# Expert layer of a two-layer trunk: U and V rows fetched by one gather, coefficients made row by row

## The edit

U and V are laid side by side in one table of 8 KB rows (the concatenation is made outside the timed program). One gather brings both halves of a row into one ring of 8 buffers of 8 KB, which TensorE's product on the V half frees. ScalarE makes the coefficient of each step by itself: Gelu of one column, a multiplication with the softmax weight (which VectorE now normalises for a whole head beforehand), and the diagonal matrix, whose ring falls from 10 to 4. The transposed tokens are kept for two tiles instead of five, the transposes for a tile are made in the third head before it, and the order of the norms at the stage's start changes.

```diff
-        RING = 6
-        DRING = 10
+        RING = 8
+        DRING = 4
         LIVE = 6
-        AHEAD, QAHEAD = 2, 5
-        LAG = 24
+        AHEAD, QAHEAD = 2, 4
+        TURN_AT = PH - QAHEAD - 1
         NG = NT * PH
...
+            row_in = [sem(f"row_in{i}") for i in range(RING)]
...
+            table = A["p_uv"].rearrange("l e d -> (l e) d")
             with ExitStack() as st:
-                ub = sb(st, "ub", [P, RING, DM])
...
-                norm_scale, norm_shift = (vb[:, 2, :], gt[:, :]), (vb[:, 3, :], shift[:, :])
+                norm_scale, norm_shift = [[ring[:, s, o:o + DM] for s in (1, RING - 1)] for o in (0, DM)]
...
                     def _(pool):
-                        def gather(n, table, ring, in_, used):
+                        for n in range(PTOP * NG):
                             i, s = n // PTOP, n % PTOP
                             if s == 0:
                                 pool.wait_ge(x_idx, i + 1)
                             if n >= RING:
-                                pool.wait_ge(used, n - RING + 1)
-                            elif n == 0 and table is table_v:
+                                pool.wait_ge(x_vmm, n - RING + 1)
+                            elif n == 0:
                                 pool.wait_ge(x_kt, 4)
                                 pool.wait_ge(n_h, 1)
+                            elif n == RING - 1:
+                                pool.wait_ge(n_h, NT)
                             G.indirect_dma_start(ring[:, n % RING, :], None, table,
-                                                 bass.IndirectOffsetOnAxis(ap=idx[:, i % LIVE, s:s + 1], axis=0)).then_inc(in_[n % RING], 16)
-
-                        for n in range(PTOP * NG + LAG):
-                            if n < PTOP * NG:
-                                gather(n, table_u, ub, u_in, x_dot)
-                            if n >= LAG:
-                                gather(n - LAG, table_v, vb, v_in, x_vmm)
+                                                 bass.IndirectOffsetOnAxis(ap=idx[:, i % LIVE, s:s + 1], axis=0)).then_inc(row_in[n % RING], 16)
...
                         def dot_row(i, s):
                             t, b, n = i // PH, i % LIVE, PTOP * i + s
-                            dve.wait_ge(u_in[n % RING], 16 * (n // RING + 1))
-                            V.tensor_tensor_reduce(out=ub[:, n % RING, :], in0=ub[:, n % RING, :], in1=h2[:, t, :], scale=1.0, scalar=0.0,
+                            dve.wait_ge(row_in[n % RING], 16 * (n // RING + 1))
+                            V.tensor_tensor_reduce(out=ring[:, n % RING, 0:DM], in0=ring[:, n % RING, 0:DM], in1=h2[:, t, :], scale=1.0, scalar=0.0,
                                                    op0=ALU.mult, op1=ALU.add, accum_out=dot[:, b, s:s + 1]).then_inc(x_dot, 1)
 
-                        def coefs(i):
+                        def shares(i):
                             b = i % LIVE
                             dve.wait_ge(x_ex, i + 1)
                             link(V.reciprocal(nm[:, b, 2:3], nm[:, b, 1:2]))
-                            dve.wait_ge(x_gelu, i + 1)
-                            V.scalar_tensor_tensor(out=coef[:, b, :], in0=dot[:, b, :], scalar=nm[:, b, 2:3], in1=fv[:, b, :],
-                                                   op0=ALU.mult, op1=ALU.mult).then_inc(x_coef, 1)
+                            V.tensor_scalar(fv[:, b, :], fv[:, b, :], nm[:, b, 2:3], None, ALU.mult).then_inc(x_w, 1)
...
 
                         rstd(0, 1)
                         norm(0)
+                        rstd(1, NT)
                         for b in range(4):
                             dve.wait_ge(x_kt, b + 1)
                             V.tensor_copy(kT[:, 4 * b:4 * b + 4, :], v4(pb[b][:, :])).then_inc(x_ke, 1)
+                        norm(1)
                         dve.wait_ge(x_iota, 16)
-                        dve.wait_ge(n_h, 1)
                         whole(route(0))
-                        rstd(1, NT)
+                        norm(2)
+                        norm(3)
                         for i in range(NG):
                             pieces = route(i + AHEAD) if i + AHEAD < NG else iter(())
                             if i == 0:
                                 pieces = itertools.chain(route(1), pieces)
+                                dve.wait_ge(n_h, NT - 1)
                             for s in range(PTOP):
+                                if s == 0 and i % PH == 0:
+                                    dve.wait_ge(n_h, i // PH + 1)
                                 dot_row(i, s)
                                 if i == 0:
                                     next(pieces, None)
+                                    if s == 0:
+                                        shares(0)
+                                        norm(NT - 1)
+                                    if s == 10:
+                                        shares(1)
                                 if s >= 2:
                                     next(pieces, None)
-                                if s == 15 and 0 <= i < NT - 1:
-                                    norm(i + 1)
-                                    dve.wait_ge(n_h, i + 2)
-                                if s == 2 and i >= 1:
-                                    coefs(i - 1)
-                                if s == 8 and i >= PH + 2 and i % PH == 2:
+                                if s == 2 and 1 <= i < NG - 1:
+                                    shares(i + 1)
+                                if s == 8 and i >= PH and i % PH == 0:
                                     close(i // PH - 1)
                             whole(pieces)
-                        coefs(NG - 1)
                         V.tensor_scalar(lbase[:, :], lbase[:, :], float(NEXP), None, ALU.add).then_inc(x_base, 1)
                         close(NT - 1)
                         dve.wait_ge(x_base, 1)
...
-                        def gelu(i):
-                            act.wait_ge(x_dot, PTOP * (i + 1))
-                            S.activation(dot[:, i % LIVE, :], dot[:, i % LIVE, :], ACT.Gelu).then_inc(x_gelu, 1)
+                        def coef_row(i, s):
+                            b, n = i % LIVE, PTOP * i + s
+                            act.wait_ge(x_dot, n + 1)
+                            S.activation(dot[:, b, s:s + 1], dot[:, b, s:s + 1], ACT.Gelu).then_inc(x_gelu, 1)
+                            act.wait_ge(x_gelu, n + 1)
+                            if s == 0:
+                                act.wait_ge(x_w, i + 1)
+                            S.activation(coef[:, b, s:s + 1], dot[:, b, s:s + 1], ACT.Copy, scale=fv[:, b, s:s + 1]).then_inc(x_coef, 1)
+                            act.wait_ge(x_coef, n + 1)
+                            if n >= DRING:
+                                act.wait_ge(x_vmm, n - DRING + 1)
+                            S.activation(diag[:, n % DRING, :], ident[:, :], ACT.Copy, scale=coef[:, b, s:s + 1]).then_inc(x_diag, 1)
...
                         def norm_evac(t):
                             for j in range(2):
                                 act.wait_ge(n_tr, 2 * t + j + 1)
-                                S.activation(hT[:, 4 * j:4 * j + 4, t * P:(t + 1) * P], v4(pb[2 + j][:, :] if t else pb[4 + j][:, :]), ACT.Copy).then_inc(n_ev, 1)
+                                S.activation(hT[:, t % 2, 4 * j:4 * j + 4, :], v4(pb[2 * (t % 2) + j][:, :] if t else pb[4 + j][:, :]), ACT.Copy).then_inc(n_ev, 1)
...
-                            if first == 0:
-                                norm_evac(0)
-                                for i in range(2):
-                                    q_evac(i)
-                                    sc_evac(i)
-                        for i in range(2, QAHEAD):
+                        norm_evac(0)
+                        for i in range(QAHEAD):
                             q_evac(i)
                             sc_evac(i)
-                        for i in range(AHEAD):
-                            weights(i)
-                        gelu(0)
+                            if i == 0:
+                                weights(0)
                         for i in range(NG):
-                            act.wait_ge(x_coef, i + 1)
                             for s in range(PTOP):
-                                n = PTOP * i + s
-                                if n >= DRING:
-                                    act.wait_ge(x_vmm, n - DRING + 1)
-                                S.activation(diag[:, n % DRING, :], ident[:, :], ACT.Copy, scale=coef[:, i % LIVE, s:s + 1]).then_inc(x_diag, 1)
+                                coef_row(i, s)
                                 if s == 5 and i >= 1 and i - 1 + QAHEAD < NG:
                                     sc_evac(i - 1 + QAHEAD)
-                                if s == 10 and 0 <= i - 1 < NT - 1:
-                                    norm_evac(i)
-                            if i + 1 < NG:
```

(63 more changed lines are left out.)

## The computation

```python
def _peer(h, wq, keys, u, v):
    ...
        q = (xi @ wq).reshape(P_TOKBLOCK, P_HEADS, 2, P_DQ // 2)
        s = jnp.einsum('nhcd,hckd->nhck', q, keys).astype(F32)
        sv, si = lax.top_k(s, P_TOPK)
        ...
        fv, fi = lax.top_k(cand, P_TOPK)
        eidx = jnp.take_along_axis(cidx, fi, -1)
        gw = jax.nn.softmax(fv, -1)
        ue = jnp.take(u, eidx, axis=0)
        ve = jnp.take(v, eidx, axis=0)
        act = jax.nn.gelu(jnp.einsum('nd,nhkd->nhk', xi, ue).astype(F32), approximate=False)
        return jnp.einsum('nhk,nhkd->nd', gw * act, ve.astype(F32))
```

## The kernel as it stood

| | |
|---|---|
| time, median of 3 runs | 6194.45 us (6184.83 to 6211.83) |
| the profiled execution: its own time, its span | 6189.54 us, 6187.9 us |
| busy in the span: PE, DVE, ACT, POOL | 5143.1, 3376.1, 1400.2, 3261.6 us |
| TensorE clock granted, mean | 0.943 |
| gathers of U and of V | 1280 each, in both layers |
| median time from issue to landing, U and V gathers alike | 7.2 us |
| dot product (L1998), mean | 1225 ns |
| GpSimd's work for one gather (L1937), U and V | 1010 and 1006 ns |
| expert stage of the first layer | about 1341 to 3091 us |

### One profiled run, no edit

The page is one execution under the profiler, slowest core; times in us unless marked ns, Lnnn a source line. Parts: engine busy times, 40 slices in busy tenths (PEclk is TensorE's granted clock), DMA queues, the critical chain, the costliest instruction groups (busy, mean ns, idle before and its releaser), DMA issues. The chain is left out here.

```text
span 6187.9 us, 68929 instructions
## 1 busy us (share of the span) xinstructions
PE 5143.1 (83%) x24692; PEld 3509.2 (57%) x24692; DVE 3376.1 (55%) x7407; ACT 1400.2 (23%) x3148; POOL 3261.6 (53%) x3126
## 2 busy tenths in 40 slices
PE   6978898986888888887769788989768888887887
PEld 5767888973444444443357678889734444443432
DVE  3355552137666666666333655521476666666663
ACT  2132232121222212222122312421112222212221
POOL 2223420227777777777621234202277777777775
PEclk8888998998999999999978889989899999999999
DMA  4310012239999999999933100122499999999998
GB/s 144 123 44 8 1 42 65 77 128 341 409 405 404 401 405 407 402 404 383 354 134 117 44 8 1 42 65 79 137 361 409 407 406 400 403 407 372 407 404 345
DMA packets 505582, 1530.52 MB, mean 247 GB/s; under 512 B 56674, under 2 KB 153650, under 8 KB 502932
## 3 DMA queue, kind: packets, MB, share of 16 engines
q0 software_dynamic: 370112, 1343.53, 55.4%
q1 hardware_dynamic: 132468, 180.39, 8.8%
q10 hardware_dynamic: 2656, 2.11, 0.1%
HBM read 1520.75 MB, written 5.09 MB: 247 GB/s over the span
## 5 line engine op out<-in xcount | busy, mean ns | idle before, releaser
L2201 PE MATMUL pb<-vb,x_diags 128*128 128x512 f32 x5120 | 2494.2, 611 | 633.5 <-DMA vb<-in_p_v,x_idx 617.4
L1998 DVE CUSTOM_DVE_ANT_0 ub<-ub,h 128x1024 f32<-128x1024 f32 x1280 | 1567.6, 1225 | 1073.6 <-DMA ub<-in_p_u,x_idx 1063.2
L2201 PEld LDWEIGHTS pb<-vb,x_diags 128*128 128x128 f32 x5120 | 872.8, 189 | 1533.6 <-issue 1304.5
L1937 POOL DMA_INDIRECT ub<-in_p_u,x_idx x1280 | 1293.3, 1010 | 486.4 <-issue 362.5
L1937 POOL DMA_INDIRECT vb<-in_p_v,x_idx x1280 | 1288.0, 1006 | 412.0 <-issue 261.5
L2167 PEld LDWEIGHTS pb<-h2T,Wq 128*128 128x128 f32 x2560 | 459.7, 192 | 501.6 <-issue 499.6
L2121 ACT ACTIVATE x_diags<-identity,x_coefs 128x128 f32<-128x128 f32 x1280 | 415.8, 392 | 546.5 <-PE pb L2201 491.1
L2167 PE MATMUL pb<-h2T,Wq 128*128 128x128 f32 x2560 | 471.4, 276 | 1.4 <-ACT h2T L2095 1.4
L244 PE MATMUL pb<-e_Whi,hS_hi 128*128 128x256 f32 x1280 | 381.7, 298 | 38.3 <-DVE e_Wlo L1819 38.3
L245 PE MATMUL pb<-e_Wlo,hS_hi 128*128 128x256 f32 x1280 | 359.8, 281 | 0.0
L246 PE MATMUL pb<-e_Whi,hS_lo 128*128 128x256 f32 x1280 | 359.4, 281 | 0.0
(11 more groups left out here) (407 smaller groups left out, 8086.8 us busy)
## 6 DMA issues: line engine op xcount, KB each, us to landing
adaW<-in_ada_w SPq DMA_DIRECT2D x40, 1024.0 KB, 10.7
e_Wg<-in_w_in SPq DMA_DIRECT2D x24, 1024.0 KB, 6.1
ub<-in_p_u,x_idx POOLq DMA_INDIRECT x1280, 7.2
vb<-in_p_v,x_idx POOLq DMA_INDIRECT x1280, 7.2
m_W<-in_w_in SPq DMA_DIRECT2D x16, 1024.0 KB, 5.8
Wq<-in_p_wq SPq DMA_DIRECT2D x8, 2048.0 KB, 17.0
g_W<-in_w_in SPq DMA_DIRECT2D x10, 1024.0 KB, 5.4
yT<-in_ada_w SPq DMA_DIRECT2D x8, 1024.0 KB, 5.5
```

Of the source, the lines that this page charges most:

```text
L1937: G.indirect_dma_start(ring[:, n % RING, :], None, table, bass.IndirectOffsetOnAxis(ap=idx[:, i % LIVE, s:s + 1], axis=0)).then_inc(in_[n ...
L1998: V.tensor_tensor_reduce(out=ub[:, n % RING, :], in0=ub[:, n % RING, :], in1=h2[:, t, :], scale=1.0, scalar=0.0, op0=ALU.mult, op1=ALU.add ...
L2201: last = mm(pb[2 * (t % 2) + j][:, :], diag[:, n % DRING, :], vb[:, n % RING, 512 * j:512 * j + 512], start=(h == 0 and s == 0), stop=(h = ...
```

## Expected

Transfers were taken to bound the expert stage: 640 steps of 2.48 us (1588), first landing 6, slower first head 10 and end about 5 make 1609 us a layer, 107 less; two layers save 214, giving 5,980 us (5,890 to 6,090).

## On the chip

The kernel now needs 3.1% less time.

The kernel after takes 5997.9 us (median of 4 runs, 5995.25 to 6004.48) against 6193.42 us before (median of 4 runs): a ratio of 0.9689, 95% interval 0.967 to 0.9709, or about 193 us less. The profiled execution took 6004.48 us with a span of 6002.8 us.

What follows compares the result with a forecast made beforehand.

Steps and rivals of the forecast that it cites:

- the transfers set the pace: Expert stage: DMA queue busy all the time at 403 GB/s, while TensorE waits 0.60 us for V each step.
- the drain: End of a layer: 25 back-to-back steps, 43.16 us, go; about 5 us stay behind the last landing.
- The pace of the packets: Expert-stage gathers: 8 KB packets run at 423 GB/s as ada_w loads did; a step takes 2.48 us, 640 take 1588.
- the beginning: Start of a layer's expert stage: 6 us for the first landing and 10 us for a slower first head.
- the end of about 5 us: Behind a layer's last landing: one dot, three short ScalarE instructions and one product, about 5 us.
- a slower first head: First head of a layer's expert stage: 10 us added to the layer's time.
- The forecast for packets no faster than 4 KB: Expert stage, 8 KB packets no faster: drain and first head alone save about 110 us, 6,085 us; no own chance.
- The slower end: Expert-stage buffer loop takes 24 us: step 3.0 us, kernel about 6,600 us; strongest way to slower, 0.08 in all.
- the longer life: Ring buffer in the expert stage: 14 to 18 us from gather to release, where 8 buffers allow 19.8 us.

## Looking back

### Why the prediction was right, and which terms were off

The prediction said that the transfers set the pace, that packets of 8 KB move at some 423 GB/s instead of 403, that the drain (43 us of products on V rows behind the last dot of a layer, since V's gathers ran 24 steps late) goes, and that both layers together save 214 us, 5,980 us. Measured: 5997.9 us, 193 us less by the ratio and 195 between the medians.

**The main cause.** A step of the expert stage had two limits of nearly equal length, the DMA engines' time for its 256 packets of 4 KB and GpSimd's time to issue two gathers, and one gather of 8 KB rows shortens both. Three kernels in the new order show the shares. With the two gathers of 4 KB put back, 6166 us, 0.4% under the kernel before (0.2 to 0.6%): the order of the work alone (each V row used right behind its dot, not 24 steps later) gives some 20 us, a tenth of the gain. With packets of 4 KB but only one gather a step (SyncE loading fixed V rows), 6093 us: taking the second gather from GpSimd gives another 70 us or so. With one gather of 8 KB, 5998 us: the longer packet gives about 95, half of the gain. From the first gather of the first layer to its last product the four kernels take 1716, 1694, 1671 and 1625 us. By these stage times, both layers taken together, the three shares are 37, 54 and 91 us: the longer packet has half by either count, and the split of the rest is uncertain by some 20 us.

**The pace of the packets** was read nearly rightly. Weight loads of 8 KB rows at the kernel's start (ada_w) ran at 410 to 437 GB/s in the trace before, 423 on average; the gathers of 8 KB run at 417 on average and 420 to 422 in most slices. A layer was put at 1609 us and took 1625. The step was put at 2.48 us and takes 2.52, which over the 607 steps from the 33rd dot to the last is 26 us too little; the beginning, with 16 us allowed on top of its steps, was put 9 us too long, and the end of about 5 us measured 4.3. The Trainium skill, "DMA: Bandwidth & Descriptors", section "Why small descriptors are slow (HBM only)", tells of a fixed cost of about 3 cycles of 32 bytes for each packet. By that a packet of 4 KB would lose some 1% against one of 8 KB (an estimate from that page); the traces agree in the direction but show 3%: two packets of 4 KB took 2 x 161 ns before, one of 8 KB 312 ns after.

**"The transfers set the pace"** was half of it. It was argued from a DMA queue that was busy all the time and from products that wait for V, and what GpSimd waits for was not asked. Its waits in the middle of the stage of the kernel before are never longer than its own 0.3 us gap: it issued without pause, 2.616 us for two gathers against a step of 2.619. With GpSimd freed and the packets left at 4 KB the step is 2.594 us. So the two limits lay 1% apart, with GpSimd's the longer. Where GpSimd was given other work of its own beside one gather of 8 KB, 2.68 us for both and a gap, the step took 2.690 us; and there the queue's share still read 99.1%, so a queue that is busy all the time doesn't show what paces. A change that had lengthened packets and left GpSimd its 2.62 us a step would hardly have got below that; no run tried it. That the forecast of the time holds all the same is in part luck: the change halved the gathers as well.

**The drain** is gone as forecast (44.6 to 4.3 us), but it hadn't been idle: 270 GB/s moved in it, V's rows, and U's rows had run ahead at the start for it. The forecast set 10 us for a slower first head against it; the way to the 33rd dot grew by 7.4 us in the kernel after, but by 17 (81 to 98 us) in the new order with two gathers of 4 KB, and that run keeps some 20 us in all where the drain alone would be 80. The forecast for packets no faster than 4 KB, 6,085 us from the drain and the first head alone, comes out only with a step of 2.56 us, the distance of two products in the trace; at the 403 GB/s that the prediction read, 2.60 us a step, the same sum gives some 55 us less and not 110, about 6140. That the run with one gather and 4 KB packets took 6093 us meets it in number by luck: most of that run's gain comes from GpSimd.

**The slower end**, a kernel of 6,600 us because a buffer takes 24 us from its gather to its release and eight no longer suffice, did not come. With five buffers instead of eight the kernel takes 6147 us, and a buffer's round is 13.1 us where the prediction had 14 to 18. Eight buffers allow 20 us, so the longer life shows no cost; with five it costs 2.5%.

**Open.** In the run that freed GpSimd, V came by another queue and from consecutive rows, so its share of some 70 us need not be GpSimd's issue alone; its packets of 4 KB took 162 ns in the median on either queue, against 161 before, so the packets themselves were no faster for it. Putting other work on GpSimd with 8 KB packets made the kernel 6224 us, the right direction but a larger dose. Why an issue takes 1.4 to 2.0 us at times, a part of GpSimd's mean, was seen and not tried by itself.

### What to carry to other kernels

A busy share near 100% on the transfers doesn't say that they alone set the pace: it read 99.1% here even where GpSimd's own work set the step. Look at what the issuing engine waits for. If its waits are only its own gaps, it is a limit too, and a change must shorten both to pay in full. Work that drained at the end of the stage was paid for here in part by a head start at its beginning, 17 of 40 us: price both ends, not the drain alone.

### What the runs showed of the hardware that was not expected

A gather's issue on GpSimd takes 0.94 us at least and up to 2.0 us. Between 1700 and 2300 us of the kernel after, the 42 issues longer than 1.3 us lay under a dot product of VectorE for 0.94 us on average, the other 196 for 0.49 us; before the change it was 0.94 (16 issues) and 0.45 us. Most of that is their length: as a share of their time it is 53 and 51% after. But of the first 0.95 us of an issue, 0.84 us lay under a dot for the long ones and 0.49 for the others. With other work on GpSimd the dot itself grew from 1225 to 1444 ns. The Trainium skill, "SBUF — State Buffer", section "SBUF: two separate sides", describes how VectorE, while it runs an instruction in a mode that uses two ports, holds the port pair that it shares with GpSimd and so keeps GpSimd from writing the descriptors of its transfers. No run here shows that the dot is such an instruction, and none took it away: that long issues begin under a dot is seen, and its cause is open.

Halving V's rows to 2 KB in the kernel before cost 365 us instead of saving any: U's gathers then took 1.31 us in the mean to issue instead of 1.01, the transfers were busy 82.9% of the time, and a step took 2.96 us. Why U's issue grew was not tried. Fewer bytes were no gain where the issue paced.
